# High factors of the decay exponents made by ScalarE instead of VectorE in the last SSD chunks of a hybrid decoder block

**Profiler page.** How to read it: one execution, slowest core, us unless ns; L and a number is a source line. 1 busy time by engine, 2 the same in 40 slices (tenths; PEclk the granted TensorE clock), 3 DMA queues, 4 the chain that set the end, 5 groups by cost and what they waited for, 6 DMA issues and landing times.

```text
span 1631.8 us, 23913 instructions; the slowest of 8 cores (1611.4 to 1631.8 us)
## 1 busy us (share of the span) xinstructions
PE 1431.5 (88%) x8390; PEld 668.0 (41%) x8390; DVE 861.4 (53%) x1216; ACT 596.8 (37%) x951; POOL 245.6 (15%) x169
## 2 busy tenths in 40 slices
PE   1888999888884779999996889998999999999974
PEld 0344444444543433434342434443444444444431
DVE  5145436888878735739481433534533333344536
ACT  1555545666665523132322334453211111111233
POOL 1244436363335210000000010000000000000000
PEclk9999999999997888889998999999999999999997
DMA  9611212120105968221266547002231312121014
GB/s 169 164 42 49 78 52 78 33 66 14 40 14 104 174 158 129 85 72 46 85 119 153 103 78 154 1 0 40 39 52 26 53 27 39 20 39 20 1 52 155
DMA packets 84643, 115.27 MB, mean 71 GB/s; under 512 B 7728, under 2 KB 54832, under 8 KB 82736
## 3 DMA queue, kind: packets, MB, share of 16 engines
q0 software_dynamic: 46816, 41.45, 18.1%
q1 hardware_dynamic: 37712, 72.29, 14.2%
HBM read 129.49 MB, written 25.69 MB: 95 GB/s over the span
## 4 chain that ended last, share of the span: by engine, by line
PE 67%; DVE 11%; ACT 8%; issue 8%; DMA 4%; SPq 1%; DVEq 0%; POOL 0%; ACTq 0%; POOLq 0%
PE PS L71 66%; ACT L77 2%; DVE sb_R L86 2%; DVE sb_RA L89 2%; DMA xr_s<-sb_xp 2%; DVE sb_RX L80 2%; DMA sb_RA<-xT_prev 1%; ACT sb_RK L77 1%; DVE sb_Sst L80 1%; DVE sb_RA L86 1%; ACT sb_R L77 1%; DVE sb_t L80 1%; DMA sb_flag<-flag 1%; ACT sb_RB L77 1%; SPq L95 1%
## 5 line engine op out<-in xcount | busy, mean ns | idle before, releaser
L71 PE MATMUL PS<-sb_R 128*128 128x512 bf16 (+2 forms) x2096 | 445.0, 366 | 33.2 <-DVE sb_R L86 17.6
L71 PEld LDWEIGHTS PS<-sb_R 128*128 128x128 bf16 x2096 | 187.7, 101 | 262.1 <-issue 102.4
L77 ACT ACTIVATE sb_sg<-PS 128x512 bf16<-128x512 f32 x88 | 52.5, 597 | 367.5 <-PE PS L71 364.4
L80 DVE TENSOR_TENSOR sb_aT<-PS,sb_sg 128x512 bf16<-128x512 f32 x88 | 60.8, 691 | 237.4 <-PE PS L71 231.2
L71 PE MATMUL PS<-sb_aT,sb_R 128*128 128x512 bf16 x704 | 163.0, 389 | 14.2 <-DVE sb_R L80 7.1
L71 PE MATMUL PS<-sb_RA 128*128 128x512 bf16 x592 | 146.5, 384 | 21.5 <-ACT sb_xbcT L77 8.3
L71 PE MATMUL PS<-sb_R,sb_Wob 128*128 128x512 bf16 x512 | 126.0, 403 | 7.0 <-ACT sb_R L77 5.8
L71 PEld LDWEIGHTS PS<-sb_aT,sb_R 128*128 128x128 bf16 x704 | 69.9, 100 | 102.2 <-issue 27.8
L71 PE MATMUL PS<-sb_R,sb_RA 128*128 128x512 bf16 x480 | 106.5, 379 | 1.0 <-DVE sb_R L86 0.9
L77 ACT ACT_TABLE_LOAD x69 | 88.5, 1283 | 41.1 <-DMA sb_flag<-flag 23.3
L80 POOL TENSOR_TENSOR sb_xw<-sb_xdt,sb_ex 128x1024 bf16<-128x1024 bf16 x31 | 68.2, 2201 | 193.0 <-DVE sb_xdt L80 193.0
(11 more groups left out here) (155 smaller groups left out, 1802.7 us busy)
## 6 DMA issues: line engine op xcount, KB each, us to landing
sb_RA<-xT_own SPq DMA_DIRECT2D x10, 1024.0 KB, 7.3
sb_RA<-xT_prev SPq DMA_DIRECT2D x8, 1024.0 KB, 7.3
sb_xp<-xT_own SPq DMA_DIRECT2D x24, 256.0 KB, 3.2
xr_s<-sb_xp SPq DMA_DIRECT2D x24, 256.0 KB, 3.3
hT_s<-sb_R SPq DMA_DIRECT2D x5, 1024.0 KB, 11.0
yT_s<-sb_ynT SPq DMA_DIRECT2D x16, 256.0 KB, 2.4
sb_R<-hT_s SPq DMA_DIRECT2D x4, 1024.0 KB, 9.0
sb_R<-w_in POOLq DMA_DIRECT2D x8, 512.0 KB, 25.9
```

The source lines that it names most:

```text
L71: return Quiet() if self.e is None else self.e.matmul(out=out, lhsT=lhsT, rhs=rhs, start=start, stop=stop)
L77: return Quiet() if self.e is None else self.e.activation(**kw)
L80: return Quiet() if self.e is None else self.e.tensor_tensor(**kw)
```

**Timings so far.**

| | before |
|---|---|
| time, median of 3 runs | 1636.24 us (1630.16 to 1793.31) |
| time of the profiled execution | 1633.56 us |
| span of its slowest core | 1631.8 us (cores 1611.4 to 1631.8) |
| PE busy | 1431.5 us, 88% |
| DVE (VectorE) busy | 861.4 us, 53% |
| ACT (ScalarE) busy | 596.8 us, 37% |
| POOL (GpSimd) busy | 245.6 us, 15% |

**Computes.**

```python
def ssd_chunked(xh, dt, A, Bg, Cg):
    ...
    dA = dtc * A.astype(f32).reshape(G, R)
    Acs = jnp.cumsum(dA, axis=2)
    seg = Acs[:, :, :, None] - Acs[:, :, None]
    decay = jnp.exp(jnp.where(causal, seg, -jnp.inf))
    CB = jnp.einsum("bclgn,bcsgn->bclsg", Cc, Bc)
    scores = CB[..., None] * decay * dtc[:, :, None]
    y_diag = jnp.einsum("bclsgr,bcsgrp->bclgrp", scores, x)
    ...
    # states are carried from chunk to chunk by chunk_decay; y_off comes from the carried state
    return (y_diag + y_off).reshape(Bsz, S, H, P)
```

**Change tried.** Seven of the 32 SUhi products move: chunk 28's r = 1 and both halves of chunks 29, 30 and 31. VectorE made each as one 128x1024 product. ScalarE makes it as eight activations of 128x128, one a head, copying the triangle with the head's dA as scale. The scale is read from dAh32, a float32 copy of the high part that VectorE writes once, for the last four chunks. In ScalarE's program r = 1 stands behind the state's copy and the GLU_MID tanh and ahead of the exponential of r = 0, and the next chunk's r = 0 stands behind that exponential and ahead of the one of r = 1.

```diff
+    dAh32 = alloc(m1, "dAh32", [128, 4, 16], F32)
...
+    def su_by_act(g, r):
+
+        return g > 28 or (g == 28 and r == 1)
...
         def exponents(g, r):
-            pe.wait_ge(*s_SUh.at(g, r))
+            pe.wait_ge(*(s_Ee.at("su", g, r) if su_by_act(g, r) else s_SUh.at(g, r)))
             pe.wait_ge(*s_SUl.at(g, r))
...
+        def su_high(g, r):
+            act.wait_ge(*s_dAs.at(7, 2))
+            act.wait_ge(*s_Em.at(g - 1, r))
+            for h in range(8):
+                ins = act.activation(out=SUhi[r][:, h, :], in_=su_bf[:], func=AF.Copy, scale=dAh32[:, g % 4, r * 8 + h:r * 8 + h + 1])
+            ins.then_inc(*s_Ee.inc("su", g, r))
+
...
+            if own(g) and su_by_act(g, 1):
+                su_high(g, 1)
             if own(g):
                 e_exp(g, 0)
+            if own(g + 1) and su_by_act(g + 1, 0):
+                su_high(g + 1, 0)
...
+                if t == 7:
+                    dve.tensor_copy(out=dAh32[:], in_=dAh[t % 2][:]).then_inc(*s_dAs.inc(t, 2))
...
-            if own(g):
+            if own(g) and not su_by_act(g, 1):
                 su_high(g, 1)
...
-            if own(g + 1):
+            if own(g + 1) and not su_by_act(g + 1, 0):
                 su_high(g + 1, 0)
```

**Effect.** Run time stayed within half a per cent, up by 0.44%.

| | before | with the change |
|---|---|---|
| median of 23 runs each | 1635.45 us (lowest 1621.30) | 1639.13 us (lowest 1633.62) |
| ratio, 95% interval | | 1.0044 (1.0023 to 1.0065), 7 us slower (4 to 11) |
| the same comparison, repeated later | 1623.61 us | 1635.97 us, ratio 1.0072 (1.0034 to 1.0110) |
| profiled execution: time; span of its slowest core | 1633.56; 1631.8 us | 1633.76; 1632.1 us |
| spans of the 8 cores | 1611.4 to 1631.8 us | 1624.1 to 1632.1 us |

A forecast was written before the change was run, and what follows sets the result against it. No engine is busy throughout; one chain crosses VectorE, ScalarE and TensorE. First two steps -0.4 us, chunk 30's +1.7, chunk 31's +3.3, together +4.6 on runs of 1630 to 1636 us: 1639.5 us, range 1633 to 1646 us.

The forecast's parts named there:

- Slower, and by under 1%: Whole kernel: +4.6 us to 1639.5 us; chance within 2% 0.98, slower by over 2% 0.01, faster by over 2% 0.01.
- The mechanism in the steps of chunks 30 and 31: TensorE waits for eight activations behind the tanh, then does 16 matmuls; the GLU matmuls start about 3.3 us later.
- The forecast's two terms: Before the GLU matmuls of chunks 30 and 31: eight activations, 1.6 us, and 16 matmuls of exponents, up to 1.88 us.
- The cost of an activation: ScalarE's 56 activations of 128x128: estimated 0.2 us apiece back to back, 1.6 us for eight heads.
- The first two steps: Chunks 28 and 29: VectorE's saved 1.21 and 2.91 us nearly used up by exponentials waiting for new activations: -0.4 us.
- The slack of 1.8 us in chunk 30's step: GLU matmuls end at 553.5, VectorE takes them up at 555.28, so 3.3 us late becomes about +1.7 us.
- Chunk 31's step, without slack: Next to no slack behind the GLU matmuls, so their 3.3 us delay counts in full: +3.3 us.
- The other side, faster by up to 5 us: If tanh and norm leave ScalarE free sooner, all four state additions come earlier: up to 5 us less, 1631 us.

**Why the prediction was right, and where its sum was too small.**

**The main cause.** The change put eight activations of ScalarE between the tanh and the exponents that TensorE does ahead of the GLU matmuls. With the second halves alone on ScalarE (32 of the 56 activations) the kernel took 1635.44 us against 1623.13 us, a ratio of 1.0080. The stage in which the change acts, from VectorE's x·dt product of chunk 28 to the first convolution matmul, took 115.8 us, as with the whole change, against 102.8 us before. With all 56 activations moved to where ScalarE was idle it took 1620.61 us against 1623.13 us, ratio 0.9982 (0.9960 to 1.0004). The place cost the time, not the work. It did so in two ways. With VectorE making the factors and the same activations kept as ballast in the same places, so that only ScalarE's own exponentials came later, the stage grew by 6.5 us; the rest of its 12.9 us is TensorE's wait for the factors, with the lower clock behind it.

**Slower, and by under 1%: right.** The forecast was 4.6 us more, to 1639.5 us, and measured were 1639.13 us and a ratio of 1.0044 (4 to 11 us). That the absolute number agrees so closely is luck: the stage grew by 12.9 us, from 102.8 to 115.7 us, nearly three times the forecast, and a repetition gave 1635.97 against 1623.61 us, ratio 1.0072 (1.0034 to 1.0110). The base of the forecast, about 1635 us, was high: the kernel before had in the first set of runs ten at 1630 to 1639 us and five at 1621 to 1623 us, and its later medians were 1623 us.

**The mechanism in the steps of chunks 30 and 31: right.** Forecast was that the GLU matmuls would start 3.3 us later, since TensorE waits for eight activations and then does 16 matmuls that had been hidden under the tanh. They start 5.03 us behind the tanh (550.07 to 555.10) instead of 0.74 us (549.17 to 549.91), 4.3 us later. The 5.03 us are 0.49 of the tanh, 2.43 of the activations, 0.44 until TensorE starts, and 1.66 of exponents. In the run with the ballast, in which TensorE did not wait for ScalarE, the GLU matmuls followed the tanh at once again, and the stage took 109.3 us. The forecast's two terms missed in opposite directions: 2.43 instead of 1.6 us for the activations, 1.66 instead of up to 1.88 us for the exponents; the 0.44 us until TensorE starts was not in it.

**The cost of an activation: too small.** The estimate was 0.2 us each back to back, 1.6 us for eight. Each lasted 0.39 us, and back to back they started 0.29 us apart (2.43 us for eight). The estimate scaled the time with the columns, but 128 columns took no less than the 0.38 us of a copy of 256 columns. Whether the scale, which is read from memory, adds to it no run shows. The Trainium skill's "ScalarE: Activation LUTs", section "Rules for kernel authors", budgets about 0.3 us for an activation whose bias is read through a pointer, plus 0.83 ns an element, by which one of 128 columns is an estimated 0.41 us; here it is the scale that is read so, the trace's 0.39 us agrees for one alone, and back to back they came 0.29 us apart.

**The first two steps: wrong.** Forecast was -0.4 us for the steps of chunks 28 and 29 together, since the saved 1.21 and 2.91 us of VectorE would be nearly used up. Measured was +2.2 us: +2.3 in chunk 28's step and -0.1 in chunk 29's. In chunk 28's step ScalarE was busy with the norm and the state's copy when the earlier addition ended, so nothing was saved, and both groups of eight (2.43 and 2.44 us) stood ahead of the second exponential, for which the scores wait. It ended 3.6 us later behind x·dt, of which 1.3 us had been hidden behind VectorE's own norm product. In chunk 29's step the addition did come 3.6 us earlier (8.0 us behind x·dt instead of 11.6). TensorE's wait for the first group, ahead of its second half of exponents, took 2.4 us of that, and the GLU matmuls, 5.22 instead of 4.08 us long at a clock of 0.69 instead of 0.89, another 1.1. Later exponentials of ScalarE, which the forecast blamed, were not the limit there: the scores came 1.7 us earlier than before.

**The slack of 1.8 us in chunk 30's step: right, the sum around it not.** Forecast was that VectorE takes the GLU matmuls up 1.8 us after they end, so that 3.3 us late becomes 1.7. The step grew by 4.1 us: the start 4.3 us later, plus 1.4 us by which the 16 GLU matmuls lasted longer, less 1.6 us of slack. Chunk 31's step, without slack, grew by 5.8 us instead of 3.3: 4.3 and 1.5.

**The clock: left out.** The GLU matmuls of chunks 30 and 31 took 5.03 and 5.67 us instead of 3.61 and 4.13, at a granted clock of 0.71 and 0.64 instead of 1.00 and 0.87 (1.00 is the upper level, 2.4 GHz; 0.5 the lower, 1.2 GHz). Ahead of those of chunk 30 TensorE had been busy for 1.05 us of the 7.4 us from 546.0 to 553.4. With 14 extra matmuls put into each of these two waits and nothing else changed, the stage fell from 115.7 to between 111.1 and 111.9 us (the medians of the kernel were 1635.97 and 1631.15 us, with ratios whose intervals overlap). The GLU matmuls of chunk 30 then started 3.3 us later than before instead of 4.3, mainly since the exponents ahead of them took 0.9 us instead of 1.66. At least about 4 of the 13 us are thus the clock; on five cores chunk 30's GLU matmuls stayed slow. The Trainium skill's "TensorE: Matmul & The Clock Gate", section "Part 1: The HAM clock gate", says that the throttled state is the default and that activity releases it; the trace agrees, 0.64 without the filling matmuls and 1.00 with them in chunk 31's step.

**The other side, faster by up to 5 us: it did not come, for the reason given.** It needed ScalarE to be free earlier than the tanh and the norm leave it. Where the activations were moved out of the way, chunk 28's step did become 2.15 us shorter than before, and on two cores the stage took 98.7 us, 4.1 us less. But on the six others most or all of it was lost to a wait of 1.4 to 4.1 us for the GLU weights, which had been hidden or under 0.5 us, and the ratio of the whole kernel, 0.9982 with an interval of 0.9960 to 1.0004, is no clear gain.

**How the terms sum.** Forecast 4.6 us. The first two steps add 2.6, chunk 30's step 2.4, chunk 31's step 2.5, and the last part of the stage, with slower GLU matmuls (9.17 instead of 8.42 us), 0.8: 12.9 us.

**What to carry to other kernels.**

When work moves to an engine with much idle time, look at where in that engine's order it lands, and what the next engine did in the shadow of the instruction just ahead of it; the same work a few instructions away cost this stage 13 us or nothing. Add to a new TensorE wait the slower matmuls behind it, by rows of the same kernel at the lower clock. For a change under 1%, read the stage on all cores before you trust the whole span, since one core's clock elsewhere can hide it, and before you count a saving, look which hidden wait (here the weights' load) comes next.

**What the runs showed of the hardware that I had not expected.**

- More work made TensorE finish sooner: 28 matmuls of 128x512 in its waits took the stage from 115.7 to between 111.1 and 111.9 us.
- Filling helped only where it reached near the end of the wait: on five cores 14 matmuls ran out in 3.19 us, nearly 3 us early, and the GLU matmuls behind took 5.30 us at a clock of 0.68; on the three others the 14 took 4.87 us and ended 1.3 us early, and the GLU matmuls took 3.62 us at 1.00.
- The kernel before has two lengths of the same stage, 102.8 us on five cores and 105.4 us on three; the GLU matmuls of chunk 31's step took 4.1 to 4.2 us on the first and 5.3 to 5.7 us on the second. The three are those on which chunk 29's GLU matmuls had waited 0.3 to 0.5 us for their weights; that the one comes from the other no run shows.
- Eight activations of 128x128 took 2.43 us, while VectorE makes the same 128x1024 product in 1.21 us. In one step it took 2.91 us while GpSimd worked beside it, but on core 3 it took 1.23 us at 526.20 us, where a GpSimd product began at 526.24 us and took 2.94 us instead of 1.90.
